# Three gate blocks of the first attention: silu through tanh, with GpSimd doing the multiply and the add

## The chip, the cores and the metric

The kernel runs on one core of one Trainium2 chip. The metric is the device time of one execution in microseconds (us). Engines are named as the profile names them: PE is the matrix engine (TensorE), PEld its weight loads, DVE the vector engine, ACT the scalar engine, POOL is GpSimd, SP the queue that issues most transfers.

## The reference, cut to what matters

The whole is a small network on 256 tokens of width 1024: a first attention layer, then two further blocks with a dense and a mixture-of-experts feed-forward. The change lies in the first attention only:

```python
q, kv, g, z = split_cols(h @ w_in, [NSA_WIDTH, 6 * NSA_KV_WIDTH, 3 * H, 3 * NSA_WIDTH])
gates = jax.nn.sigmoid(g).reshape(B, S, 3, H, 1)
zs = jax.nn.silu(z).reshape(B, S, 3, H, dh)
...
o = jnp.stack([o_cmp, o_slc, o_win], axis=2)      # compressed, selected, window attention
y = jnp.sum(gates * o * zs, axis=2).reshape(B, S, NSA_WIDTH)
return y @ w_out
```

z is 3 x 1024 columns wide. silu(v) = v * sigmoid(v) = 0.5 * (v * tanh(v / 2) + v).

## The kernel before, in words

Every engine has its own instruction stream, written out by hand; semaphores order them. Weights arrive by DMA (SP queue) in units of 128x2048 words into six buffers `raw`. Each unit is split in two halves of 128x1024: ACT copies a half to the rounded part `whi` (L743, L752), DVE subtracts to get the rest `wlo` (L1207, L1216), and PE multiplies with three products: data high x weight high (L1889), data low x weight high (L1890), data high x weight low (L1894). `whi` and `wlo` have three buffers each, so the splitting runs up to four halves ahead of PE, in this stage.

z is computed in six blocks n = 0 to 5 of 512 columns: blocks 0, 1 gate the compressed attention, 2, 3 the selected one, 4, 5 the window one. A block is four quarters on PE (`z_half(4n)` to `z_half(4n+3)`, L2061), of 12 matmuls of 128x512, into two PSUM banks, one for each of two tiles of 128 rows. When it is done ACT writes silu(z) from the banks to the SBUF tile `zt`, one instruction for each row tile (`z_silu`, L902 to L910), and increments `z_done`. PE waits for that before it starts a next block in the same banks (L2069). DVE then multiplies the attention's output by it and adds to `y` (`z_product`, L1380: L1387 for n below 2, else L1389 and L1390).

From block 2 on this is woven with 16 steps of attention by the list `NSA_ORDER` (L2539 to L2551), which the streams of PE, ACT and DVE all walk. In slot s stand: attention step s on every engine; in slots 5, 9, 13, 17 ("y", 2 to 5) on DVE, behind step s; in slots 3, 7, 11, 15 ("s", 2 to 5) `z_silu` on ACT; then ("z", 8 + s), a quarter of z on PE, a half unit of splitting on ACT. On DVE the half unit's splitting stands directly behind the attention step, ahead of ("y", n).

One attention step s (four heads): on PE the product p x v of step s - 2 (L2134), the scores of step s (L2148) and the transposes of the probabilities of step s - 1 (L1853). On DVE four instructions that add the bias and take the maximum (L1352, reading PSUM and the SBUF tile `bias`), a scaling of 4 columns (L1356), and in odd steps reciprocals (L1369), a 128x8 product of two SBUF tiles (L1373) and the scaled output (L1375). On ACT a copy of the transposed probabilities (L927), then four exponentials (L934), which PE's transposes of the next slot wait for. Step s + 4 repeats step s; four slots hold one z block.

ACT's functions come in tables; where the next function is not in the table that is loaded, the trace has an ACT_TABLE_LOAD ahead of it, put there automatically. GpSimd (L637 on) does no arithmetic in this stage: it issues two transfers (L659 behind L658, and L661 behind `logits_done` 16). Its only arithmetic on large tiles is at L702 and L705, much later.

Of the kernel before, what the change touches and what calls it, by code (L numbers as in the profile page):

```python
# [15 lines left out]
P = 128  # L16
# [101 lines left out]
def build(nc, t, out):  # L118
# [31 lines left out]
    with ExitStack() as ctx:  # L150
# [38 lines left out]
        with ExitStack() as nsa:  # L189
# [13 lines left out]
            vs = sb("vs", [P, 2, NT, NG * DH], scope=nsa)  # L203
            cbias = sb("cbias", [P, NT, NH, NC_], scope=nsa)
            cmpw = sb("cmpw", [P, CB + 6 * DH], scope=nsa)
# [3 lines left out]
            kcT = sb("kcT", [P, NG * NC_], scope=nsa)  # L209
            gate = sb("gate", [P, NT, 3 * NH], scope=nsa)  # L210
            cst = sb("cst", [P, 3, NT * NH], scope=nsa)
            grow = sb("grow", [P, NT, NH], scope=nsa)
# [18 lines left out]
            gateT = vs[0:3 * NH, 0, 0, :]  # L231
            fold = cst[:].rearrange("p a n -> p (a n)")[:, 0:NG * NC_]
            y = tok
# [87 lines left out]
        first_half_loaded = sem("first_half_loaded")  # L321
        warm_set = sem("warm_set")
        unit_loaded = [sem(f"unit_loaded{s}", 16 * UNITS_ROUND // RAW) for s in range(RAW)]
# [39 lines left out]
        xt_loaded = [sem(f"xt_loaded{half}") for half in range(2)]  # L363
        eps_set = sem("eps_set")
        windows_done = sem("windows_done")
# [42 lines left out]
        exp_done = sem("exp_done")  # L408
        z_done = sem("z_done")
        yh_done = sem("yh_done")  # L410
# [32 lines left out]
        p_early_loaded = sem("p_early_loaded")  # L443
        p_early_split_high = sem("p_early_split_high")
        p_early_split_low = sem("p_early_split_low")
        p_early_copied = sem("p_early_copied")
        hcT_made = sem("hcT_made")
        fold_set = sem("fold_set")
        gate_pad_set = sem("gate_pad_set")
        gate_turned = sem("gate_turned")  # L450
# [186 lines left out]
        def _(pool):  # L637
            def small(semaphore, dst, src):
                pool.dma_start(dst, src).then_inc(semaphore, 16)

            pool.memset(epst[:], EPS).then_inc(eps_set, 1)
            pool.memset(tinyt, TINY).then_inc(eps_set, 1)
            pool.memset(whi[:, U["gate"] % SPL, KD * 3 * NH:KD * 3 * NH + P - 3 * NH].bitcast(F32), 0.0).then_inc(gate_pad_set, 1)
            pool.memset(wlo[:, U["gate"] % SPL, KD * 3 * NH:KD * 3 * NH + P - 3 * NH].bitcast(F32), 0.0).then_inc(gate_pad_set, 1)
# [3 lines left out]
            small(cmp_loaded, cmpw[:], t["c_cmp"])  # L648

# [63 lines left out]
        def _(act):  # L713
# [125 lines left out]

            act.wait_ge(eps_set, 2)  # L840
            AC(st[:, 60:61], epst[:, 0:1], ACT.Copy)
# [60 lines left out]
            def z_silu(n):  # L902
                b = B["z"] + n
                act.wait_ge(half_used, g.through(b))
                if n:

                    act.wait_ge(z_used, n)
                for T in range(NT):
                    ins = AC(zt[:, T, :], ps[:, z_bank(n) + T, :], ACT.Silu, scale=factor(T))
                ins.then_inc(z_done, 1)  # L910

# [45 lines left out]
            act.wait_ge(p_early_loaded, 16)
            AC(p_early_high[:], p_early[:], ACT.Copy).then_inc(p_early_split_high, 1)
            split_to(U["nsa_out"] + 3)
# [228 lines left out]
        def _(dve):  # L1188
# [50 lines left out]

            V.memset(warm, 1.0).then_inc(warm_set, 1)  # L1240
# [14 lines left out]
            dve.wait_ge(tab_product, 2)  # L1255
            V.tensor_copy(cbias[:].rearrange("p t h c -> p t c h"),
                          ps[:, 5, 0:NT * NC_ * NH].rearrange("p (t c h) -> p t c h", t=NT, c=NC_))\
# [6 lines left out]
            dve.wait_ge(con_loaded, 16)  # L1264
            V.tensor_tensor(fold, ident[:, 0:NG * NC_], ident[:, CW:CW + NG * NC_], ALU.add).then_inc(fold_set, 1)
            dve.wait_ge(cmp_loaded, 16)
# [29 lines left out]
            dve.wait_ge(kcvc_product, 1)  # L1296
            V.tensor_copy(kcT[:], ps[:, 3, 0:NG * NC_]).then_inc(kcT_done, 1)
            for half in range(2):
# [7 lines left out]
            for j in range(2):  # L1306
                ins = V.tensor_tensor(
                    lc[:].rearrange("p t (i j) c -> p j t i c", j=2)[:, j],
                    ps[:, 4 + j, 0:NT * 8 * NC_].rearrange("p (t i c) -> p t i c", t=NT, i=8),
                    cbias[:].rearrange("p t (i j) c -> p j t i c", j=2)[:, j], ALU.add)  # L1310
            step(ins)
# [68 lines left out]
            def z_product(n):  # L1380

                br, half = n // 2, n % 2
                dve.wait_ge(z_done, n + 1)
                dve.wait_ge(o_evac, max(1, 2 * (n - 1) + 1))
                c = slice(half * NB, (half + 1) * NB)
                if br == 0:
                    V.tensor_tensor(y[:, :, c], zt[:], ob[:, :, c], ALU.mult).then_inc(z_used, 1)  # L1387
                else:
                    step(V.tensor_tensor(ob[:, :, c], zt[:], ob[:, :, c], ALU.mult))  # L1389
                    V.tensor_tensor(y[:, :, c], y[:, :, c], ob[:, :, c], ALU.add).then_inc(z_used, 1)  # L1390
                dve.wait_ge(z_used, n + 1)
# [22 lines left out]
            y_low_part(1)  # L1414
            dve.wait_ge(p_early_split_high, 1)
            V.tensor_tensor(p_early_low[:], p_early[:], p_early_high[:].bitcast(F32), ALU.subtract).then_inc(p_early_split_low, 1)
            split_to(U["nsa_out"] + 3)
# [430 lines left out]
        def _(pe):  # L1848
# [107 lines left out]

            pe.wait_ge(warm_set, 1)
            for _ in range(WARM):
# [18 lines left out]
            pe.wait_ge(high_done, 2 * U["gate"] + 2)  # L1977
            pe.wait_ge(gate_pad_set, 2)
            for k in range(KD):
# [73 lines left out]
            pe.wait_ge(banks_free[(B["cmp"]) % 2], g.freed(B["cmp"]))  # L2053
            pe.wait_ge(fold_set, 1)
            for kv in range(2):
                for j in range(2):
                    o = (kv * 2 + j) * NG * NC_
                    ins = mm(ps[:, 2, o:o + NG * NC_], hc[:, kv, j * P:(j + 1) * P], fold, start=True, stop=True)
            ins.then_inc(hc_turned, 1)

            def z_half(i):  # L2061

                n = i // 4
                if i == 4:
# [53 lines left out]
            def att(i):  # L2118

                if i >= 2:  # L2120
# [67 lines left out]
            pe.wait_ge(p_early_split_low, 1)  # L2188
            products(U["p0"], 2, NB, tile_of(p_early_high), tile_of(p_early_low), 0,
# [350 lines left out]
for _slot in range(18):  # L2540
# [138 lines left out]
```

## Time and profile before

| | us |
|---|---|
| three runs: median (lowest to highest) | 1726.53 (1726.35 to 1727.39) |
| the profiled execution, its own time | 1728.23 |
| its span (first to last instruction) | 1726.1 |
| PE busy | 1710.5 |
| DVE busy | 1378.9 |
| ACT busy | 1241.1 |
| POOL busy | 43.5 |
| the attention stage of the change | 118 to 212 in the span |

The page and the rows give times from the start of the span. The profiled execution took 1728.23 us, of which 2.1 lie around the span; the median of the runs is 1.70 below it. A group of the trace is named by line, engine and operation, with the tiles it writes and reads; an arrow `<-` ahead of a line names what ended the idle time before it. The granted clock of PE is 0.998 of full over the execution.

### The profile page before, as it was taken

Reading aid. Unit: us, or ns where it says so; the run is one execution under the profiler, and the core shown is the slowest. Engines: PE = TensorE matmul, PEld = TensorE weight load, DVE = VectorE, ACT = ScalarE, POOL = GpSimd, SP = SyncE. Lnnn points to the kernel's source line nnn. Section 1 sums busy time; section 2 is a strip of 40 time slices with the busy share of each in tenths; the row PEclk is TensorE's granted clock in tenths of the full one; section 3 lists DMA queues with packets and bytes.
Section 4 is the critical chain, followed back from the end, with each engine's and each line's share of the span. In section 5 each row is a group of like instructions: output and inputs, shape, how many; then the busy total and the mean of one; then the engine's idle time right before and its main releaser. Section 6 shows DMA issues by size and latency. Waiting matters only on the chain.

```text
span 1726.1 us, 25308 instructions
## 1 busy us (share of the span) xinstructions
PE 1710.5 (99%) x8729; PEld 1441.7 (84%) x8729; DVE 1378.9 (80%) x1621; ACT 1241.1 (72%) x1566; POOL 43.5 (3%) x37
## 2 busy tenths in 40 slices
PE   9999999999999999999999999999999999999998
PEld 7878879898888879888888888888888888888886
DVE  5666676777774576789899898899898998988995
ACT  6657765655553565788787887887888878878875
POOL 0000000000000000000000000000000000001401
PEclk9999999999999999999999999999999999999999
DMA  9942244359646454389999999999999999999993
GB/s 327 339 182 99 92 172 177 122 209 419 250 180 230 143 193 168 108 344 370 377 390 372 379 392 365 382 392 368 391 377 377 392 372 377 387 369 386 387 353 123
DMA packets 76940, 510.51 MB, mean 296 GB/s; under 512 B 8311, under 2 KB 8439, under 8 KB 19664
## 3 DMA queue, kind: packets, MB, share of 16 engines
q1 hardware_dynamic: 70384, 484.17, 73.0%
q0 software_dynamic: 6496, 25.52, 4.5%
q8 instruction: 39, 0.64, 0.1%
q14 instruction: 21, 0.17, 0.0%
HBM read 485.02 MB, written 24.64 MB: 295 GB/s over the span
## 4 chain that ended last, share of the span: by engine, by line
PE 93%; DVE 2%; DMA 2%; ACT 1%; issue 1%; POOL 0%; SPq 0%; POOLq 0%; DVEq 0%; ACTq 0%
PE ps L1889 23%; PE ps L1894 23%; PE ps L1890 23%; PE ps L2254 6%; PE ps L1853 4%; PE ps L2261 3%; PE ps L2239 1%; PE ps L2232 1%; PE ps L2233 1%; PE ps L2134 1%; DVE wlo L1207 1%; DMA raw<-in_w_fixed_dram 1%; PE ps L1874 1%; PE ps L1878 1%; PE ps L1882 1%
## 5 line engine op out<-in xcount | busy, mean ns | idle before, releaser
L1207 DVE TENSOR_TENSOR wlo<-raw,whi 128x1024 fp32r<-128x1024 f32 x890 | 1032.9, 1223 | 130.5 <-ACT whi L743 129.9
L743 ACT ACTIVATE whi<-raw 128x1024 fp32r<-128x1024 f32 x890 | 887.7, 1056 | 115.4 <-PE ps L1894 90.8
L1889 PE MATMUL ps<-whi,xgh 128*128 128x512 f32 x896 | 353.5, 395 | 0.8 <-DVE xgl L1819 0.8
L1890 PE MATMUL ps<-whi,xgl 128*128 128x512 f32 x896 | 348.9, 389 | 0.0
L1894 PE MATMUL ps<-wlo,xgh 128*128 128x512 f32 x896 | 276.5, 390 | 0.9 <-DVE wlo L1207 0.9
L1894 PEld LDWEIGHTS ps<-wlo,xgh 128*128 128x128 f32 x896 | 168.1, 188 | 36.8 <-DVE wlo L1207 1.3
L1889 PEld LDWEIGHTS ps<-whi,xgh 128*128 128x128 f32 x896 | 168.3, 188 | 34.6 <-issue 1.0
L1890 PEld LDWEIGHTS ps<-whi,xgl 128*128 128x128 f32 x896 | 168.4, 188 | 33.4
L1889 PE MATMUL ps<-whi,mTh 128*128 128x512 f32 x448 | 175.9, 393 | 0.0
L1890 PE MATMUL ps<-whi,mTl 128*128 128x512 f32 x448 | 174.4, 389 | 0.0
L1894 PE MATMUL ps<-wlo,mTh 128*128 128x512 f32 x448 | 138.0, 389 | 0.0
L1889 PE MATMUL ps<-whi,xx 128*128 128x512 f32 x320 | 129.5, 405 | 0.2
L1890 PE MATMUL ps<-whi,xx 128*128 128x512 f32 x320 | 125.0, 391 | 0.0
L2254 PE MATMUL ps<-xx,whi 128*128 128x512 f32 x416 | 104.4, 393 | 0.0
L1894 PEld LDWEIGHTS ps<-wlo,mTh 128*128 128x128 f32 x448 | 84.1, 188 | 17.7
L1889 PEld LDWEIGHTS ps<-whi,mTh 128*128 128x128 f32 x448 | 84.1, 188 | 17.0
L1890 PEld LDWEIGHTS ps<-whi,mTl 128*128 128x128 f32 x448 | 84.2, 188 | 17.0
L1026 ACT ACTIVATE gt<-ps 128x512 f32<-128x512 f32 x56 | 33.6, 600 | 78.4 <-PE ps L1894 78.3
L2254 PEld LDWEIGHTS ps<-xx,whi 128*128 128x128 f32 x416 | 74.9, 189 | 13.4
L1894 PE MATMUL ps<-wlo,xx 128*128 128x512 f32 x320 | 85.7, 390 | 0.0
L1889 PEld LDWEIGHTS ps<-whi,xx 128*128 128x128 f32 x320 | 60.2, 188 | 13.5 <-DVE xx L1617 1.4
L1894 PEld LDWEIGHTS ps<-wlo,xx 128*128 128x128 f32 x320 | 60.1, 188 | 12.8
(378 smaller groups left out, 1970.3 us busy)
## 6 DMA issues: line engine op xcount, KB each, us to landing
raw<-in_w_moe_dram SPq DMA_DIRECT2D x336, 1024.0 KB, 7.1
raw<-in_w_fixed_dram SPq DMA_DIRECT2D x111, 1024.0 KB, 5.1
tokens_scratch<-zeros POOLq DMA_DIRECT2D x1, 8704.0 KB, 45.5
y_scratch<-zeros POOLq DMA_DIRECT2D x2, 2304.0 KB, 57.3
y_scratch<-yo SPq DMA_DIRECT2D x18, 256.0 KB, 7.0
xin<-tokens_scratch SPq DMA_DIRECT2D x8, 512.0 KB, 7.7
raw<-in_w_fixed_dram SPq DMA_DIRECT2D x6, 512.0 KB, 4.1
bias_scratch<-revb POOLq DMA_DIRECT2D x1, 3072.0 KB, 37.7
```

Of the source, the lines that this page charges most:

```text
L743: AC(whi[:, v % SPL, c], raw[:, v % RAW, c], ACT.Copy).then_inc(high_done, 1)
L1026: AC(gt[:, 0, :], ps[:, pair(b), :], ACT.Silu).then_inc(banks_free[b % 2], 1)
L1207: V.tensor_tensor(wlo[:, v % SPL, c], raw[:, v % RAW, c], whi[:, v % SPL, c].bitcast(F32), ALU.subtract).then_inc(low_done, 1)
L1853: return nc.tensor.transpose(dst, src, ident if idn is None else idn)
L1874: mm(o, hi(k0 + k, T), wh[:, k, :], start=first and k == 0, stop=False)
L1878: mm(o, hi(k0 + k, T), wl[:, k, :], start=False, stop=False)
L1882: ins = mm(o, lo(k0 + k, T), wh[:, k, :], start=False, stop=last and k == nk - 1)
L1889: mm(o, hi(k0 + k, T), wh[:, k, :], start=first and k == 0, stop=False)
L1890: mm(o, lo(k0 + k, T), wh[:, k, :], start=False, stop=False)
L1894: ins = mm(o, hi(k0 + k, T), wl[:, k, :], start=False, stop=last and k == nk - 1)
L2254: mm(ps[:, wide(b) + c, :], wh[:, k, c * P:(c + 1) * P], xx[:, kk].rearrange("p a n -> p (a n)"), start=kk == 0, stop=False, skip_group_ch ...
L2261: ins = mm(ps[:, wide(b) + c, 0:S], wl[:, k, c * P:(c + 1) * P], xh[:, kk, :], start=False, stop=kk == KD - 1, skip_group_check=True)
```

## The change

Blocks 2, 3 and 4 of z get another way to silu. ACT now copies them out of their banks, scaled, to `zt` (one instruction for each row tile, as before, but `Copy`, and each increments the semaphore by itself). One slot later (list entry "h" in slots 4, 8 and 12, behind the splitting) ACT computes tanh(zt / 2) of both row tiles in one 128x1024 instruction into `z_tanh`. GpSimd multiplies it by `zt` and adds `zt`, two 128x1024 instructions; the factor 0.5 goes into DVE's product, which becomes a `scalar_tensor_tensor` (for n = 5 with factor 1.0). DVE's `z_product(n)` for these blocks waits for GpSimd. `z_tanh` lies over `cbias`, `cmpw`, `kcT` and `cst`, which are dead by then and are made one tensor for it. Blocks 0, 1 and 5 keep `Silu`.

On PE the first quarter of blocks 3, 4, 5 (`z_half` 12, 16, 20) takes its high-weight matmuls row tile by row tile, and waits for the copy of the first row tile ahead of the first and for that of the second ahead of the second. Some semaphores are merged into others (`warm_set` and `fold_set` into `vector_set`; `eps_set` and `gate_pad_set` into `const_set`; the two of `p_early` into `yh_done` and `yl_done`).

```diff
+Z_BY_TANH = (2, 3, 4)
...
+            cmp_rest = sb("cmp_rest", [P, n_cbias + n_cmpw + n_kcT + 3 * NT * NH], scope=nsa)
...
+            z_tanh = cmp_rest[:, 0:NT * NB].rearrange("p (t n) -> p t n", t=NT)
...
@@ gpsimd
             small(postg_loaded, postg[:], t["post_norm_gain"][0:1].broadcast_to([P, D]))
+            for n in Z_BY_TANH:
+
+                pool.wait_ge(z_tanh_done, n - 1)
+                pool.tensor_tensor(z_tanh, z_tanh, zt[:], ALU.mult).then_inc(z_gated, 1)
+                pool.wait_ge(z_gated, 2 * n - 3)
+                pool.tensor_tensor(zt[:], z_tanh, zt[:], ALU.add).then_inc(z_gated, 1)
             pool.wait_ge(logits_done, 16)
...
@@ scalar
                 for T in range(NT):
-                    ins = AC(zt[:, T, :], ps[:, z_bank(n) + T, :], ACT.Silu, scale=factor(T))
-                ins.then_inc(z_done, 1)
+                    AC(zt[:, T, :], ps[:, z_bank(n) + T, :], ACT.Copy if n in Z_BY_TANH else ACT.Silu, scale=factor(T))\
+                        .then_inc(z_copied, 1)
+
+            def z_tanhs(n):
+
+                act.wait_ge(z_copied, 2 * n + 2)
+                AC(z_tanh, zt[:], ACT.Tanh, scale=0.5).then_inc(z_tanh_done, 1)
...
+                elif kind == "h":
+                    z_tanhs(i)
...
@@ vector
-                dve.wait_ge(z_done, n + 1)
+                if n in Z_BY_TANH:
+                    dve.wait_ge(z_gated, 2 * n - 2)
+                else:
+                    dve.wait_ge(z_copied, 2 * n + 2)
...
-                    step(V.tensor_tensor(ob[:, :, c], zt[:], ob[:, :, c], ALU.mult))
+                    step(V.scalar_tensor_tensor(out=ob[:, :, c], in0=zt[:], scalar=0.5 if n in Z_BY_TANH else 1.0, in1=ob[:, :, c], op0=ALU.mult,
+                                                op1=ALU.mult))
...
@@ tensor
+            def z_first_half(u, outs, free, n_free):
+
+                wh, wl = split_view(u, KU, NB)
+                ks = range(KU // 2)
+                pe.wait_ge(high_done, g.at(high_done, 2 * u + 1))
+                for T, o in enumerate(outs):
+                    if T:
+                        pe.wait_ge(free, n_free)
+                    for k in ks:
+                        mm(o, X[0](k, T), wh[:, k, :], start=k == 0, stop=False)
+                        mm(o, X[1](k, T), wh[:, k, :], start=False, stop=False)
+                pe.wait_ge(low_done, g.at(low_done, 2 * u + 1))
+                for k in ks:
+                    for T, o in enumerate(outs):
+                        ins = mm(o, X[0](k, T), wl[:, k, :], start=False, stop=False)
+                ins.then_inc(half_used, 1)
...
-                    pe.wait_ge(z_done, 1 if n == 2 else n)
+                    pe.wait_ge(z_copied, 2 if n == 2 else 2 * n - 1)
                 u = i // 2
+                if i % 4 == 0 and i >= 12:
+                    z_first_half(U["z"] + u, [ps[:, z_bank(n) + T, :] for T in range(NT)], z_copied, 2 * n)
+                    return
...
@@ NSA_ORDER
         NSA_ORDER.append(("z", 8 + _slot))
+    if _slot in (4, 8, 12):
+        NSA_ORDER.append(("h", 1 + _slot // 4))
```

## Rows read from the trace of the kernel before

**Rows 1.** The page, part 1: busy time of each engine.

```profile
PE 1710.5 (99%) x8729; PEld 1441.7 (84%) x8729; DVE 1378.9 (80%) x1621; ACT 1241.1 (72%) x1566; POOL 43.5 (3%) x37
```

**Rows 2.** The chain that ended last, 118 to 212 us, by line.

```profile
by line: PE ps L2134 22.1%; PE ps L1889 14.8%; PE ps L1890 14.7%; PE ps L1894 14.6%; PE ps L1853 13.6%; PE ps L2148 13.2%; ACT sg L934 1.5%; ACT L934 1.4%; DVE pT L1361 1.3%; PE ps L1874 1.0%; PE ps L1878 1.0%; PE ps L1882 0.7%; issue 0.4%
```

**Rows 3.** The stretches view: busy us (and instructions) of PE, PEld, DVE, ACT, POOL; clock; DMA.

```profile
165.00:188.00 23.00, 23.00 (x157) 19.72 (x155) 14.48 (x50) 18.28 (x46) 0.00 (x0) 1.00 0.21 71
```

**Rows 4.** The waits of PE, 60 to 240 us: total, times, longest.

```profile
PE ps L2134 <- DVE pT L1361: 0.4, 1, 0.4
```

**Rows 5.** Line view of L909 and L934: min/median/max ns, first and last start.

```profile
L909 ACT ACTIVATE zt<-ps,st x12: 680/684/690, 105.0 to 205.8; 128x512 f32<-128x512 f32 x12
...
L909 ACT ACT_TABLE_LOAD  x5: 1283/1283/1283, 103.7 to 203.9; - x5
...
L934 ACT ACT_TABLE_LOAD  x4: 1283/1283/1283, 117.9 to 185.6; - x4
```

**Rows 6.** Timeline of PE: start, us, engine, line, op.

```profile
131.36 1.09 PE L1853 MATMUL ps<-con,sg 128*128 128x128 f32 x8
...
137.52 1.09 PE L1853 MATMUL ps<-con,sg 128*128 128x128 f32 x8
...
154.18 1.09 PE L1853 MATMUL ps<-con,sg 128*128 128x128 f32 x8
```

**Rows 7.** Timeline of ACT, 132 to 154 us; idle time before in brackets.

```profile
132.49 1.03 ACT L927 ACTIVATE pT<-ps 128x1024 f32<-128x1024 f32 x1 [1.53 <-PE ps L1853]
...
133.41 0.50 ACT L934 ACTIVATE sg<-sg,ast 128x256 f32<-128x256 f32 x1
...
135.50 1.28 ACT L909 ACT_TABLE_LOAD   x1
...
141.24 0.40 ACT L934 ACTIVATE sg<-sg,ast 128x128 f32<-128x128 f32 x1
...
142.79 1.04 ACT L752 ACTIVATE whi<-raw 128x1024 fp32r<-128x1024 f32 x1
...
151.26 0.51 ACT L934 ACTIVATE sg<-sg,ast 128x256 f32<-128x256 f32 x1 [1.05 <-DVE ast L1356]
...
153.16 0.19 ACT L934 ACTIVATION_READ_ACCUMULATOR sg<-sg,ast 128x1 f32 x1
```

**Rows 8.** Line views: durations of a 128x1024 activation and a three-operand DVE instruction.

```profile
L1004 ACT ACTIVATE gt<-gt x7: 1061/1063/1064, 363.6 to 498.3; 128x1024 f32<-128x1024 f32 x7
...
L1441 DVE SCALAR_TENSOR_TENSOR h<-ob,st,h x8: 477/480/483, 234.6 to 237.4; 128x256 f32<-128x256 f32 x8
```

**Rows 9.** POOL's one two-input instruction: timeline of POOL.

```profile
1608.23 7.39 POOL L702 TENSOR_SCALAR y_low<-y_low,gk 128x1024 f32<-128x1024 f32 x2 [5.77 <-DMA y_low<-y_scratch,rowy]
...
1615.70 5.47 POOL L705 TENSOR_TENSOR h<-h,y_low 128x2048 f32<-128x2048 f32 x1
```

**Rows 10.** DVE beside it: line view of L1207 for 1615.4 to 1621.5 us; timeline.

```profile
L1207 DVE TENSOR_TENSOR wlo<-raw,whi x2: 1211/3425/5639, 1615.5 to 1616.6; 128x1024 fp32r<-128x1024 f32 x2
...
1608.54 0.69 DVE L1507 TENSOR_TENSOR mTl<-ps,mTh 128x512 fp32r<-128x512 f32 x1 [0.63 <-ACT mTh L1017]
```

**Rows 11.** Timeline of DVE, 144 to 152 us.

```profile
144.76 0.17 DVE L1356 TENSOR_SCALAR ast<-ast 128x4 f32<-128x4 f32 x1
...
145.11 0.17 DVE L1373 TENSOR_TENSOR grow<-grow,gate 128x8 f32<-128x8 f32 x1
...
145.92 1.22 DVE L1216 TENSOR_TENSOR wlo<-raw,whi 128x1024 fp32r<-128x1024 f32 x1
...
147.05 1.22 DVE L1389 TENSOR_TENSOR ob<-zt,ob 128x1024 f32<-128x1024 f32 x1
...
149.56 0.42 DVE L1352 CUSTOM_DVE_ANT_0 sg<-ps,bias 128x256 f32<-128x256 f32 x1
```

**Rows 12.** From the last exponential to PE's transposes: timeline.

```profile
120.62 0.19 ACT L934 ACTIVATION_READ_ACCUMULATOR sg<-sg,ast 128x1 f32 x1
...
120.86 0.66 PE L1853 MATMUL ps<-con,sg 128*128 128x128 f32 x4
```

More of the change, by code:

```diff
@@ L203, in build @@
             vs = sb("vs", [P, 2, NT, NG * DH], scope=nsa)
-            cbias = sb("cbias", [P, NT, NH, NC_], scope=nsa)
-            cmpw = sb("cmpw", [P, CB + 6 * DH], scope=nsa)
+            n_cbias, n_cmpw, n_kcT = NT * NH * NC_, CB + 6 * DH, NG * NC_
+            cmp_rest = sb("cmp_rest", [P, n_cbias + n_cmpw + n_kcT + 3 * NT * NH], scope=nsa)
+            cbias = cmp_rest[:, 0:n_cbias].rearrange("p (t h c) -> p t h c", t=NT, h=NH)
+            cmpw = cmp_rest[:, n_cbias:n_cbias + n_cmpw]
+            kcT = cmp_rest[:, n_cbias + n_cmpw:n_cbias + n_cmpw + n_kcT]
+            cst = cmp_rest[:, n_cbias + n_cmpw + n_kcT:].rearrange("p (a n) -> p a n", a=3)
+            z_tanh = cmp_rest[:, 0:NT * NB].rearrange("p (t n) -> p t n", t=NT)
             pos2 = cmpw[:, 0:CB].rearrange("p (a m) -> p a m", a=2)
@@ L208, in build @@
             w2v = cmpw[:, CB + 4 * DH:].rearrange("p (j d) -> p j d", j=2)
-            kcT = sb("kcT", [P, NG * NC_], scope=nsa)
             gate = sb("gate", [P, NT, 3 * NH], scope=nsa)
-            cst = sb("cst", [P, 3, NT * NH], scope=nsa)
             grow = sb("grow", [P, NT, NH], scope=nsa)
@@ L231, in build @@
             gateT = vs[0:3 * NH, 0, 0, :]
-            fold = cst[:].rearrange("p a n -> p (a n)")[:, 0:NG * NC_]
+            fold = cst.rearrange("p a n -> p (a n)")[:, 0:NG * NC_]
             y = tok
@@ L321, in build @@
         first_half_loaded = sem("first_half_loaded")
-        warm_set = sem("warm_set")
+        vector_set = sem("vector_set")
         unit_loaded = [sem(f"unit_loaded{s}", 16 * UNITS_ROUND // RAW) for s in range(RAW)]
@@ L363, in build @@
         xt_loaded = [sem(f"xt_loaded{half}") for half in range(2)]
-        eps_set = sem("eps_set")
+        const_set = sem("const_set")
         windows_done = sem("windows_done")
@@ L408, in build @@
         exp_done = sem("exp_done")
-        z_done = sem("z_done")
+        z_copied = sem("z_copied")
+        z_tanh_done = sem("z_tanh_done")
+        z_gated = sem("z_gated")
         yh_done = sem("yh_done")
@@ L443, in build @@
         p_early_loaded = sem("p_early_loaded")
-        p_early_split_high = sem("p_early_split_high")
-        p_early_split_low = sem("p_early_split_low")
         p_early_copied = sem("p_early_copied")
         hcT_made = sem("hcT_made")
-        fold_set = sem("fold_set")
-        gate_pad_set = sem("gate_pad_set")
         gate_turned = sem("gate_turned")
@@ L639, in small @@
                 pool.dma_start(dst, src).then_inc(semaphore, 16)
[L641 to L644, printed above, removed]
+            pool.memset(epst[:], EPS).then_inc(const_set, 1)
+            pool.memset(tinyt, TINY).then_inc(const_set, 1)
+            pool.memset(whi[:, U["gate"] % SPL, KD * 3 * NH:KD * 3 * NH + P - 3 * NH].bitcast(F32), 0.0).then_inc(const_set, 1)
+            pool.memset(wlo[:, U["gate"] % SPL, KD * 3 * NH:KD * 3 * NH + P - 3 * NH].bitcast(F32), 0.0).then_inc(const_set, 1)
             pool.wait_ge(unit_loaded[1], 16)
@@ L647, in _ @@
             small(con_loaded, con[:, FIRST:], t["small"][:, FIRST:])
-            small(cmp_loaded, cmpw[:], t["c_cmp"])
+            small(cmp_loaded, cmpw, t["c_cmp"])
             pool.wait_ge(rev_ready, 1)
@@ L837, in evac_scaled @@
                 ins.then_inc(banks_free[b % 2], blocks)
-            act.wait_ge(eps_set, 2)
+            act.wait_ge(const_set, 2)
             AC(st[:, 60:61], epst[:, 0:1], ACT.Copy)
@@ L957, in _ @@
             act.wait_ge(p_early_loaded, 16)
-            AC(p_early_high[:], p_early[:], ACT.Copy).then_inc(p_early_split_high, 1)
+            AC(p_early_high[:], p_early[:], ACT.Copy).then_inc(yh_done, 1)
             split_to(U["nsa_out"] + 3)
@@ L1238, in router_columns @@
                 ins.then_inc(router_x_dve, 1)
-            V.memset(warm, 1.0).then_inc(warm_set, 1)
+            V.memset(warm, 1.0).then_inc(vector_set, 1)
             for half in range(2):
@@ L1255, in _ @@
             dve.wait_ge(tab_product, 2)
-            V.tensor_copy(cbias[:].rearrange("p t h c -> p t c h"),
+            V.tensor_copy(cbias.rearrange("p t h c -> p t c h"),
                           ps[:, 5, 0:NT * NC_ * NH].rearrange("p (t c h) -> p t c h", t=NT, c=NC_))\
@@ L1264, in _ @@
             dve.wait_ge(con_loaded, 16)
-            V.tensor_tensor(fold, ident[:, 0:NG * NC_], ident[:, CW:CW + NG * NC_], ALU.add).then_inc(fold_set, 1)
+            V.tensor_tensor(fold, ident[:, 0:NG * NC_], ident[:, CW:CW + NG * NC_], ALU.add).then_inc(vector_set, 1)
             dve.wait_ge(cmp_loaded, 16)
@@ L1296, in _ @@
             dve.wait_ge(kcvc_product, 1)
-            V.tensor_copy(kcT[:], ps[:, 3, 0:NG * NC_]).then_inc(kcT_done, 1)
+            V.tensor_copy(kcT, ps[:, 3, 0:NG * NC_]).then_inc(kcT_done, 1)
             for half in range(2):
@@ L1309, in _ @@
                     ps[:, 4 + j, 0:NT * 8 * NC_].rearrange("p (t i c) -> p t i c", t=NT, i=8),
-                    cbias[:].rearrange("p t (i j) c -> p j t i c", j=2)[:, j], ALU.add)
+                    cbias.rearrange("p t (i j) c -> p j t i c", j=2)[:, j], ALU.add)
             step(ins)
@@ L1414, in _ @@
             y_low_part(1)
-            dve.wait_ge(p_early_split_high, 1)
-            V.tensor_tensor(p_early_low[:], p_early[:], p_early_high[:].bitcast(F32), ALU.subtract).then_inc(p_early_split_low, 1)
+            dve.wait_ge(yh_done, 3)
+            V.tensor_tensor(p_early_low[:], p_early[:], p_early_high[:].bitcast(F32), ALU.subtract).then_inc(yl_done, 1)
             split_to(U["nsa_out"] + 3)
@@ L1954, in turn_rows @@
                         ins.then_inc(h_turned, 1)
-            pe.wait_ge(warm_set, 1)
+            pe.wait_ge(vector_set, 1)
             for _ in range(WARM):
@@ L1977, in _ @@
             pe.wait_ge(high_done, 2 * U["gate"] + 2)
-            pe.wait_ge(gate_pad_set, 2)
+            pe.wait_ge(const_set, 4)
             for k in range(KD):
@@ L2053, in _ @@
             pe.wait_ge(banks_free[(B["cmp"]) % 2], g.freed(B["cmp"]))
-            pe.wait_ge(fold_set, 1)
+            pe.wait_ge(vector_set, 2)
             for kv in range(2):
@@ L2125, in att @@
                     if k == 0:
-                        pe.wait_ge(z_done, 2)
+                        pe.wait_ge(z_copied, 4)
                     if k % 2 == 0:
@@ L2179, in _ @@
                         if i == 0:
-                            pe.wait_ge(z_done, 6)
+                            pe.wait_ge(z_copied, 12)
                         else:
@@ L2187, in _ @@
             pe.wait_ge(yl_done, 2)
-            pe.wait_ge(p_early_split_low, 1)
+            pe.wait_ge(yl_done, 3)
             products(U["p0"], 2, NB, tile_of(p_early_high), tile_of(p_early_low), 0,
```

## The prediction

> **What bounds the kernel now.** I read the page's busy times first: PE is busy for 99% of the span, the others for 80% and less [rows 1]. A matmul's end is modelled, so a high share alone proves little; the question for a change in one stage is who ends the waits there. The chain of waits for 118 to 212 us is made of PE's own lines: all but some 5% [rows 2]. Of the rest, the two shares of L934 (1.5% and 1.4%) are the exponentials of step 0 and their table load, behind z_silu(1), which the change leaves as it is; L1361 is the DVE copy at slot 16, also left. The stretches view has PE busy for 23.00 of 23.00 us at clock 1.00 in one whole period of four slots, ACT for 18.28 and DVE for 14.48 [rows 3]. The list of PE's waits has a single one in this stage, 0.4 us behind L1361 [rows 4]. So here PE is the bound, nothing that ACT or DVE do faster can give more than about 0.4 us, and they cost time only once they make PE wait. The loads of this stage use 0.21 of the DMA engines [rows 3].
>
> Periods repeat every 22.8 us, so I work out block 2 (slots 3 to 7, 132 to 155 us) and take it three times, for n = 2, 3, 4.
>
> **The change, part by part.**
>
> *Table loads.* Silu and Exp lie in different tables: L909 has 5 loads, L934 has 4, of 1.283 us each [rows 5]. With Copy in place of Silu for three blocks the three loads ahead of L909 and the three that bring Exp back go, 7.7 us of ACT, if tanh needs none of its own. No row shows a tanh. From below it costs no load; from above the same two loads for each block as Silu did. No row decides it; I take the lower end, as the only other function that ACT runs between exponentials here, Copy, needs no load, and keep the upper end as rival 3. The Trainium skill (ScalarE: Activation LUTs, section Table sets: the hidden batching unit) lists tanh in the set whose anchor is exp, so by it there is no load; no run shown here tests that. All this saving lies on ACT, which PE does not wait for: 0 us on the path.
>
> *The copies* take what Silu took, 0.684 us for each row tile, since the 0.684 of L909 is that of any scaled evacuation of this form; 0 on the path. They start at 135.50, where the load stood [rows 5, 7].
>
> *Row tiles one behind the other on PE.* The same 8 + 4 matmuls of the same shape, with the same weight loads; waits that are satisfied sooner than z_done was, and PE did not wait for that one [rows 4]. 0 us either way; bounds 0 and the 0.4 us that PE waits at all.
>
> *Merged semaphores.* Each is incremented by an engine whose order already puts the event there. Of the waits on them none stands in this stage but the last two of `p_early`, behind the same instruction as before: 0 us.
>
> *Tanh* is one 128x1024 activation; the nearest row is Silu of that size, 1.06 us [rows 8]. When does it end? ACT's copy of step 3's probabilities starts 1.13 us after PE's transposes do (131.36 to 132.49), so at 137.52 + 1.13 = 138.65; exponentials start 0.92 later (132.49 to 133.41): 139.57; four of them take 1.55 (141.24 to 142.79): 141.12; the half unit 1.04: 142.16; tanh 1.06: **143.22** [rows 6, 7].
>
> *GpSimd.* The nearest row is L705, two SBUF inputs, 128x2048, 5.47 us [rows 9]. It was recorded from 1615.70 on, but the half unit on DVE that began at 1615.48 took its normal 1.21, to 1616.69, and the next one took 5.64 instead of 1.21 [rows 10]. I read this so: a DVE instruction with two SBUF inputs and a POOL instruction with two exclude each other. POOL waited for the first, worked from 1616.69 to 1621.17, 4.48 us, and the second DVE one was held for 4.43 us. For 1024 columns that is 2.24 us, from above 5.47 / 2 = 2.73, from below the 1.22 that DVE takes for the size [rows 11]. I take 2.24. With 0.08 us from one POOL instruction to the next (7.39 from 1608.23 to 1615.70) and as much for the handover, say 0.1 each: first 143.3 to 145.55, second, behind the small L1373 that slips in for 0.17, 145.75 to **148.0** [rows 9, 11].
>
> *DVE,* the queue in which the new wait stands. Before, its half unit began at 145.92 and z_product(2) at 147.05, 1.13 later [rows 11]. Now the half unit has two SBUF inputs and is ready while POOL's add runs: it is held until 148.0, and z_product(2) begins at 148.0 + 1.13 = 149.13, 2.08 us late. The three-operand form adds a little: 0.48 us for 256 columns [rows 8], where two operands at 1.03 ns a column (1.22 for 1024) would be some 0.42; I take 0.06, from below 0, from above 0.5 (were each column dearer). Queued behind it is attention step 6 on DVE (149.56 [rows 11]), now 2.14 us late. ACT's exponentials of step 6 wait for just that (idle 1.05 behind L1356), so they end 2.14 us later than 153.35 (153.16 + 0.19). PE's transposes at 154.18 need them. From an exponential's end to PE's start there are 0.05 us (120.62 + 0.19 = 120.81 to 120.86), so the slack was 154.18 - 0.05 - 153.35 = 0.78 us [rows 6, 7, 12]. PE waits 2.14 - 0.78 = **1.36 us**.
>
> This wait is not given back: PE has no other idle time in the period, and the later steps are released by PE itself. What is late next is step 7 on DVE, by some 0.2 us, with more slack than that. Two more periods: 3 x 1.36 = 4.1 us. The transfer that stands behind the new loop in POOL's queue (L661) waits for step 15's logits, which come two steps after block 4's product; 0 us.
>
> *Sum:* against the profiled execution 1728.23 + 4.1 = 1732.3; the median of the runs is 1.70 below that execution, so 1726.53 + 4.1 = **1730.6 us**. With 2.73 for each POOL instruction PE waits 2.34 each time, 7.0 in all.
>
> **The rivals.**
>
> *1. POOL is in time, so no slowdown.* If the exclusion of L705 is not one of the whole instruction at this size, DVE's half unit runs as before and z_product starts when POOL ends, at 148.0: 0.95 + 0.06 late, less 0.78 of slack leaves 0.23, three times 0.7 us: 1727.2. If POOL takes 1.6 us or less for each instruction (146.7 in all, the point from which it decides: 146.7 + 1.13 = 147.83 = 147.05 + 0.78), PE does not wait at all: 1726.5. For it: ACT, freed of the loads, may reach tanh earlier than I add up. Against it: the held 5.64 us [rows 10].
>
> *2. More of DVE is held.* L1356 stands at 144.76, within POOL's multiply. No row shows such a scaling beside POOL; a DVE instruction with one SBUF input and one from PSUM was not held there (0.69 at 1608.54 beside L702 [rows 9, 10]). If it is held until 145.55, L1373 comes at 145.9, finds POOL's add running and waits to 147.9; z_product follows 1.94 later (145.11 to 147.05 [rows 11]) at 149.84, 2.85 late with the 0.06; PE waits 2.07, three times 6.2: 1732.7. The Trainium skill (SBUF — State Buffer, section Who interferes with whom) says that a tensor_scalar from SBUF to SBUF can use both port pairs and then does contend with GpSimd; it bears on this rival, and the trace of before neither shows nor excludes it.
>
> *3. Tanh needs its own table.* Then its end moves by 1.28 us, and all behind it: 1.36 + 1.28 = 2.64, three times 7.9: 1734.4 [rows 5].
>
> *4. A gain.* It would need PE to have waited for Silu, and the list of its waits has no such entry [rows 4]; at most 0.4 us.
>
> **How the numbers follow.** About 0.2% (3.5 us) is what a measurement of this kernel can tell from no change. The forecast has 0.45, its own range 1729.5 to 1733 (bounds of POOL's duration nearer the lower one), four fifths of it above 1730.0; rival 1 0.31, rival 2 0.17, rival 3 0.05, rival 4 0.02. Slower: 0.36 + 0.17 + 0.05 = 0.58; within 0.2%: 0.09 + 0.30 = 0.39; faster 0.03, mostly for what I overlook. The range runs from 1726.5, below which lie part of rival 1 and rival 4, to 1734.0, above which lie rival 3 and POOL's upper bound.
>
> **What would show it.** In the changed kernel: no table load at L909 but for n = 0 and 5, and tanh without one; tanh ending near 143.2; two POOL instructions of about 2.3 us; the DVE half unit behind step 5 lasting some 2.8 instead of 1.22; PE waiting three times 1.4 us for the exponentials, at its transposes in slots 7, 11 and 15. If POOL ends before 146.7, or the half unit keeps its 1.22, I am wrong towards no change; if L1356 or L1373 stretch to over 0.5 us, towards rival 2; a wait of PE anywhere else would mean that I followed the wrong queue.

## The result, and the profile after

The changed kernel takes 1734.65 us (median of 6 runs, 1733.23 to 1736.24), the kernel before 1726.44 in the same comparison (6 runs, 1725.74 to 1727.39): ratio 1.0048, interval 1.0039 to 1.0058, so 8.2 us slower. The forecast was 1730.6 in a range that ended at 1734.0: the direction is right, the size twice too small. The profiled execution of the changed kernel took 1734.05 us, span 1731.9.

The list of PE's waits, 60 to 250 us (who waited for whom: total, times, longest), has a new head against [rows 4]:

```profile
PE ps L1872 <- ACT sg L947: 5.8, 3, 1.9
...
PE ps L2173 <- DVE pT L1376: 0.4, 1, 0.4
```

L1872 are the transposes (L1853 before), L947 the exponentials (L934). The timeline of PE shows the three waits where the prediction put them, in slots 7, 11 and 15:

```profile
156.16 1.09 PE L1872 MATMUL ps<-con,sg 128*128 128x128 f32 x8 [1.93 <-ACT sg L947]
...
180.97 1.10 PE L1872 MATMUL ps<-con,sg 128*128 128x128 f32 x8 [1.91 <-ACT sg L947]
...
207.38 1.09 PE L1872 MATMUL ps<-con,sg 128*128 128x128 f32 x8 [1.93 <-ACT sg L947]
```

The transposes of slot 7 started at 154.18 before [rows 6]; now at 156.16, 1.98 later, where the forecast had 1.36. On ACT, table loads and tanh (line views and timeline), beside [rows 5, 8]:

```profile
L917 ACT ACTIVATE zt<-ps,st x12: 667/680/688, 105.0 to 213.4; 128x512 f32<-128x512 f32 x12
...
L917 ACT ACT_TABLE_LOAD  x2: 1283/1283/1283, 103.7 to 211.5; - x2
...
L923 ACT ACTIVATE cmp_rest<-zt x3: 1041/1047/1047, 142.0 to 193.3; 128x1024 f32<-128x1024 f32 x3
...
142.05 1.04 ACT L923 ACTIVATE cmp_rest<-zt 128x1024 f32<-128x1024 f32 x1
```

L917 has 2 loads instead of 5 (blocks 0 and 5), tanh none: it ended at 143.09, forecast 143.22. Then POOL, against the estimate from [rows 9]:

```profile
143.17 2.39 POOL L665 TENSOR_TENSOR cmp_rest<-cmp_rest,zt 128x1024 f32<-128x1024 f32 x1 [28.73 <-ACT cmp_rest L923]
...
145.64 2.38 POOL L667 TENSOR_TENSOR zt<-cmp_rest,zt 128x1024 f32<-128x1024 f32 x1
...
167.99 2.39 POOL L665 TENSOR_TENSOR cmp_rest<-cmp_rest,zt 128x1024 f32<-128x1024 f32 x1 [19.98 <-ACT cmp_rest L923]
```

2.39 and 2.38 us where I had taken 2.24, ending at 148.02 (forecast 148.0). So far every step holds. The timeline of DVE, against [rows 11], is where it parts:

```profile
144.75 0.84 DVE L1371 TENSOR_SCALAR ast<-ast 128x4 f32<-128x4 f32 x1
...
145.50 0.23 DVE L1384 RECIPROCAL grow<-ast 128x4 f32<-128x4 f32 x2
...
145.76 2.27 DVE L1388 TENSOR_TENSOR grow<-grow,gate 128x8 f32<-128x8 f32 x1
...
148.07 0.69 DVE L1390 TENSOR_TENSOR ob<-ps,grow 128x512 f32<-128x512 f32 x1
...
148.68 1.22 DVE L1231 TENSOR_TENSOR wlo<-raw,whi 128x1024 fp32r<-128x1024 f32 x1
...
149.81 1.22 DVE L1407 SCALAR_TENSOR_TENSOR ob<-zt,ob 128x1024 f32<-128x1024 f32 x1
...
152.33 0.42 DVE L1367 CUSTOM_DVE_ANT_0 sg<-ps,bias 128x256 f32<-128x256 f32 x1
```

L1371 is the scaling (L1356 before), L1388 the 128x8 product (L1373), L1231 the half unit (L1216), L1407 the gate's product (L1389). The scaling of four columns, 0.17 us of work, lasts 0.84: it ends at 145.59, when POOL's multiply does (145.56). So the 128x8 product comes at 145.76, after POOL's add has begun at 145.64, and lasts 2.27, to the add's end. The half unit behind it keeps 1.22. The gate's product begins at 149.81, 2.76 late, and step 6 at 152.33 instead of 149.56, 2.77 late; less the slack of 0.78 that is 1.99, and PE's transposes are 1.98 late.

Second, the stretches view shows what no case of mine had, a granted clock of PE that falls (columns as in [rows 3]):

```profile
142.00:165.00 23.00, 21.07 (x142) 17.90 (x142) 17.05 (x50) 14.54 (x38) 4.76 (x2) 1.00 0.21 84
...
165.00:188.00 23.00, 21.09 (x130) 17.80 (x128) 14.81 (x40) 14.27 (x40) 4.76 (x2) 0.93 0.21 69
...
181.00:182.00 1.00, 1.00 (x9) 1.00 (x10) 0.90 (x7) 0.87 (x1) 0.00 (x0) 1.00 0.96 229
...
183.00:184.00 1.00, 1.00 (x4) 0.81 (x3) 0.73 (x1) 1.00 (x5) 0.00 (x0) 0.50 0.19 78
...
184.00:185.00 1.00, 1.00 (x4) 0.72 (x4) 0.00 (x0) 1.00 (x6) 0.00 (x0) 0.50 0.00 0
...
186.00:187.00 1.00, 1.00 (x10) 0.94 (x8) 0.00 (x0) 0.55 (x1) 0.00 (x0) 1.00 0.00 0
```

Behind the second wait PE works at 0.50, the lower of its two levels (1.2 GHz), from about 182 to 186 us, having stood idle for 1.91 until 180.97. A 128x512 matmul then starts 0.43 us after the last (182.86 to 183.29) instead of 0.23, and the distance from one POOL multiply to the next grows from 24.82 (143.17 to 167.99) to 26.39 (to 194.38): 1.57 us more. By the end of the stage, at the DVE copy of slot 16, the changed kernel is 7.6 us behind (213.9 against 206.3): 3 x 2.0 + 1.6.

### The profile page after: what moved, and what is told of

Read it like the earlier page. It is cut to its first block, busy times and chain, and to the rows that moved or that the text cites. A ratio compares the mean times of both kernels' runs of the same rounds, so it can differ in the third digit from the quotient of the medians.

```text
span 1731.9 us, 25311 instructions
## 1 busy us (share of the span) xinstructions
PE 1712.1 (99%) x8729; PEld 1442.4 (83%) x8729; DVE 1386.6 (80%) x1621; ACT 1235.7 (71%) x1563; POOL 57.8 (3%) x43
## 4 chain that ended last, share of the span: by engine, by line
PE 92%; DVE 3%; ACT 2%; DMA 1%; issue 1%; SPq 0%; POOL 0%; ACTq 0%; DVEq 0%
PE ps L1908 22%; PE ps L1913 22%; PE ps L1909 22%; PE ps L2293 6%; PE ps L1872 3%; PE ps L2300 3%; PE ps L2278 1%; PE ps L2271 1%; PE ps L2272 1%; PE ps L1893 1%; PE ps L1901 1%; PE ps L1897 1%; DVE wlo L1222 1%; PE ps L2173 1%; PE ps L2408 1%
## 5 line engine op out<-in xcount | busy, mean ns | idle before, releaser
L1908 PE MATMUL ps<-whi,xx 128*128 128x512 f32 x308 | 125.3, 407 | 0.2
L1909 PE MATMUL ps<-whi,xx 128*128 128x512 f32 x308 | 121.2, 393 | 0.0
```

The costliest lines, as they stand in the source:

```text
L1908: mm(o, hi(k0 + k, T), wh[:, k, :], start=first and k == 0, stop=False)
L1909: mm(o, lo(k0 + k, T), wh[:, k, :], start=False, stop=False)
```

## The experiments

All compare with runs of the kernel before on the same chip. Theory H: DVE's instructions with two SBUF inputs, and the scaling from SBUF to SBUF, are held while POOL's two-input instructions run (the runs show which instructions are held and until when, not the path in the chip that they share). Theory W: the new wait in DVE's queue costs by itself. Theory R: some of it comes from the rest of the change.

### The hold without the wait

```diff
-                pool.tensor_tensor(zt[:], z_tanh, zt[:], ALU.add).then_inc(z_gated, 1)
+                pool.tensor_tensor(z_tanh, z_tanh, zt[:], ALU.add).then_inc(z_gated, 1)
...
-                if n in Z_BY_TANH:
-                    dve.wait_ge(z_gated, 2 * n - 2)
-                else:
-                    dve.wait_ge(z_copied, 2 * n + 2)
+                dve.wait_ge(z_copied, 2 * n + 2)
...
+                if n - 1 in Z_BY_TANH:
+                    act.wait_ge(z_gated, 2 * (n - 1) - 2)
```

> The changed kernel, but DVE does not wait for GpSimd and does not use its result (the gate of the three blocks is half of z; GpSimd's two instructions run at the same place on the same tiles and write only z_tanh). Theory H (the instructions of DVE that need the shared way to SBUF are held while GpSimd works): L1371 lasts 0.84, L1388 2.3 as in the changed kernel, PE waits three times 2.0 us, time 1733 to 1736, the same as the changed kernel. Theory W (the new wait in DVE's queue is what costs): no hold counts, PE waits under 0.3 us each time, 1726 to 1728.

Measured: 1734.15 us against 1726.38, ratio 1.0044 (1.0030 to 1.0057), as slow as the changed kernel. Its DVE and PE rows are those of the changed kernel:

```profile
144.00 0.84 DVE L1373 TENSOR_SCALAR ast<-ast 128x4 f32<-128x4 f32 x1
...
145.01 2.29 DVE L1390 TENSOR_TENSOR grow<-grow,gate 128x8 f32<-128x8 f32 x1
...
PE ps L1871 <- ACT sg L949: 5.8, 3, 1.9
```

The wait for GpSimd's result costs nothing: when the held instructions are through, POOL has long ended. Theory W falls.

### Neither hold nor wait

```diff
-            for n in Z_BY_TANH:
...
-                pool.tensor_tensor(zt[:], z_tanh, zt[:], ALU.add).then_inc(z_gated, 1)
...
-                if n in Z_BY_TANH:
-                    dve.wait_ge(z_gated, 2 * n - 2)
-                else:
-                    dve.wait_ge(z_copied, 2 * n + 2)
+                dve.wait_ge(z_copied, 2 * n + 2)
...
+                if n - 1 in Z_BY_TANH:
+                    act.wait_ge(z_tanh_done, n - 2)
```

> The changed kernel with GpSimd's two instructions and DVE's wait for them left out (the gate of the three blocks is half of z); copies, tanh, the order of row tiles, the three-operand product stay. If all the cost comes from GpSimd's instructions: within 0.5 us of the kernel before, no wait of PE for L947's exponentials, granted clock 0.998. Theory R (the rest, ACT's or PE's new order, costs part of it): 1 us or more above the kernel before.

Measured: 1726.55 against 1726.38, ratio 1.0000 (0.9991 to 1.0009); PE's waits in the stage are those of before. And with Silu kept for all blocks, so that only PE's order, the semaphore for each row tile and the three-operand product remain:

```diff
-Z_BY_TANH = (2, 3, 4)
+Z_BY_TANH = ()
...
-    if _slot in (4, 8, 12):
+    if False:
```

> The changed kernel with Silu kept for all blocks: what is left of the change is PE's row tile order in z_half 12, 16, 20, the semaphore for each row tile and the three-operand product. Within 0.3 us of the kernel before (PE does not wait for the copies in either), table loads as before.

Measured: 1726.11 against 1726.28, ratio 0.9999 (0.9990 to 1.0008). Theory R falls, as neither kernel is slower than the one before, and so does a gain from the 7.7 us of table loads, as the first of them has lost these loads and is no faster.

### The wait without the hold, and a longer one

```diff
-                pool.tensor_tensor(z_tanh, z_tanh, zt[:], ALU.mult).then_inc(z_gated, 1)
-                pool.wait_ge(z_gated, 2 * n - 3)
-                pool.tensor_tensor(zt[:], z_tanh, zt[:], ALU.add).then_inc(z_gated, 1)
+                for i in range(5):
+                    pool.memset(z_tanh, 0.0).then_inc(z_gated, 1)
+                    pool.wait_ge(z_gated, 5 * (n - 2) + i + 1)
...
-                    dve.wait_ge(z_gated, 2 * n - 2)
+                    dve.wait_ge(z_gated, 5 * (n - 1))
```

> The changed kernel with GpSimd's two instructions replaced by five memsets of z_tanh of 0.96 us each (no SBUF input; the gate is half of z), DVE still waits for the last. GpSimd ends near 148.3 as before. Theory H: DVE's L1371, L1388 and half unit keep 0.17, 0.17 and 1.22; z_product begins near 148.3 instead of 147.05 and PE waits 1.3 - 0.8 = 0.5 us three times: 1727.5 to 1728.5, clock as before. Theory W: the wait costs what the change costs, 1733 or more.

Measured: 1727.64 against 1726.38 (1.0007; 0.9998 to 1.0016). The timeline of DVE, POOL and the waits of PE:

```profile
142.56 5.00 POOL L666 MEMSET cmp_rest<- 128x1024 f32 x5 [28.70 <-ACT cmp_rest L923]
...
144.16 0.40 DVE L1371 TENSOR_SCALAR ast<-ast 128x4 f32<-128x4 f32 x1
...
144.62 0.17 DVE L1388 TENSOR_TENSOR grow<-grow,gate 128x8 f32<-128x8 f32 x1
...
145.43 1.22 DVE L1231 TENSOR_TENSOR wlo<-raw,whi 128x1024 fp32r<-128x1024 f32 x1
...
147.60 1.23 DVE L1407 SCALAR_TENSOR_TENSOR ob<-zt,ob 128x1024 f32<-128x1024 f32 x1 [0.95 <-POOL cmp_rest L666]
...
PE ps L1872 <- ACT sg L947: 1.0, 3, 0.4
```

POOL is as busy (5.00 us), yet the 128x8 product and the half unit keep 0.17 and 1.22: a memset reads nothing. DVE waits 0.95 us for it in the open and PE 1.0 us in three times. The scaling takes 0.40 instead of 0.17. It too is held to the end of what POOL is doing, though that is a memset: the second of the five runs from 143.57 to 144.53, and the scaling ends at 144.56. The 128x8 product at 144.62 stands within the third (from 144.59) and is not held. So in these runs the two differ: the product was held by POOL's instructions that read SBUF and not by the memset, the scaling by both. With seven memsets:

```diff
-                for i in range(5):
+                for i in range(7):
...
-                    pool.wait_ge(z_gated, 5 * (n - 2) + i + 1)
+                    pool.wait_ge(z_gated, 7 * (n - 2) + i + 1)
...
-                    dve.wait_ge(z_gated, 5 * (n - 1))
+                    dve.wait_ge(z_gated, 7 * (n - 1))
```

> As e3_wait_only, with seven memsets instead of five: GpSimd ends 2.0 us later, so PE waits 0.35 + 2.0 = 2.35 us three times, 7.1 in all, with no instruction of DVE held. If the clock falls with PE's waits whatever their cause: falls to half in the stage as in the changed kernel, 1734 to 1737. If it falls only with GpSimd's two-input work: 1733.4, clock 0.998 and none in the stage.

Measured: 1736.75 against 1726.24 (1.0063; 1.0049 to 1.0076), 10.5 us.

```profile
PE ps L1872 <- ACT sg L947: 7.1, 3, 2.4
...
142.00:165.00 23.00, 20.67 (x133) 17.36 (x132) 12.75 (x45) 13.15 (x34) 6.69 (x7) 0.93 0.22 84
...
165.00:188.00 23.00, 20.62 (x134) 17.46 (x131) 13.98 (x46) 14.68 (x41) 6.68 (x7) 1.00 0.20 69
...
188.00:211.00 23.00, 20.62 (x136) 17.67 (x136) 14.03 (x50) 13.27 (x35) 7.22 (x8) 0.95 0.24 78
```

7.1 us of waits, and a clock of 0.93 and 0.95 in two of the three periods. No instruction of DVE is held by a two-input POOL instruction here: the clock falls with PE's waits of this length, not with GpSimd's work. 10.5 - 7.1 = 3.4 is two falls of 1.6 to 1.7.

### Which held instruction costs

The add left out:

```diff
-                pool.tensor_tensor(z_tanh, z_tanh, zt[:], ALU.mult).then_inc(z_gated, 1)
-                pool.wait_ge(z_gated, 2 * n - 3)
-                pool.tensor_tensor(zt[:], z_tanh, zt[:], ALU.add).then_inc(z_gated, 1)
+                pool.tensor_tensor(z_tanh, z_tanh, zt[:], ALU.mult).then_inc(z_gated, 2)
...
-                    step(V.scalar_tensor_tensor(out=ob[:, :, c], in0=zt[:], scalar=0.5 if n in Z_BY_TANH else 1.0, in1=ob[:, :, c], op0=ALU.mult,
+                    step(V.scalar_tensor_tensor(out=ob[:, :, c], in0=z_tanh if n in Z_BY_TANH else zt[:], scalar=0.5 if n in Z_BY_TANH else 1.0, in1=ob[:, :, c], op0=ALU.mult,
```

> The changed kernel with GpSimd's add left out (the gate of the three blocks is half of z tanh(z/2)); DVE waits for the multiply alone. Theory H: L1371 is held to the multiply's end (0.84), L1388 finds GpSimd idle and keeps 0.17, z_product begins 0.7 us late, inside the slack of 0.78: no wait of PE over 0.1 us, 1726 to 1727. If the first held instruction were what costs: PE waits, above 1730.

Measured: 1726.71 against 1726.24 (1.0002; 0.9993 to 1.0011), no wait of PE for the exponentials. The timeline of DVE:

```profile
144.14 0.91 DVE L1369 TENSOR_SCALAR ast<-ast 128x4 f32<-128x4 f32 x1
...
145.22 0.17 DVE L1386 TENSOR_TENSOR grow<-grow,gate 128x8 f32<-128x8 f32 x1
```

The 0.74 us by which the scaling is held lies inside the slack of 0.78. And the case of the forecast, in which the scaling is not held:

```diff
-                    V.tensor_scalar(ast_[:, i, 1, :], ast_[:, i, 0, :], -SC, None, ALU.mult)\
+                    V.tensor_reduce(ast_[:, i, 1, :], ast_[:, i, 0, :].unsqueeze(2), AX, ALU.max)\
```

> The changed kernel, with DVE's scaling L1371 (one SBUF input, SBUF output) replaced by a reduction over one element (bias without the factor, which cancels in the softmax), to see the case of the forecast, in which the scaling is not held. Theory H with the scaling as the first link: the reduction keeps under 0.3 us, L1388 is held to the end of the multiply (to about 145.6) and slips in ahead of the add; the half unit is held instead, PE waits three times 1.2 to 1.5 us, 3.6 to 4.5 in all, 1730 to 1731.5 plus what the clock takes. Rival: the reduction is held as well and nothing changes, three times 2.0.

Measured: 1730.35 against 1726.24 (1.0022; 1.0013 to 1.0031). The timeline of DVE and the waits of PE:

```profile
144.35 0.16 DVE L1371 TENSOR_REDUCE ast<-ast 128x4 f32<-128x4 f32 x1
...
144.71 0.48 DVE L1388 TENSOR_TENSOR grow<-grow,gate 128x8 f32<-128x8 f32 x1
...
145.83 2.88 DVE L1231 TENSOR_TENSOR wlo<-raw,whi 128x1024 fp32r<-128x1024 f32 x1
...
148.63 1.21 DVE L1407 SCALAR_TENSOR_TENSOR ob<-zt,ob 128x1024 f32<-128x1024 f32 x1
...
PE ps L1872 <- ACT sg L947: 3.3, 3, 1.1
```

The reduction keeps 0.16 us within POOL's multiply (142.78 to 145.16), the 128x8 product slips in ahead of the add (0.48), the half unit is held instead (2.88): the chain of the forecast, with 1.2 us for a block (POOL's multiplies are 24.0 apart instead of 22.8). The median of 1730.35 is close to the forecast's 1730.6, in part by luck: three times 1.2 is 3.6 of the 4.1 us, where the forecast had three times 1.36. The trace is that of the fastest of the eleven runs (1729.38) and does not show the rest. So the error of the chain on DVE comes down to one instruction of 0.17 us that was taken as not held.

### How the blocks add up

One block:

```diff
-Z_BY_TANH = (2, 3, 4)
+Z_BY_TANH = (2,)
...
-    if _slot in (4, 8, 12):
+    if _slot in (4,):
```

> The changed kernel with block 2 alone through tanh and GpSimd (blocks 3 and 4 keep Silu in ACT). Theory H, costs add up: PE waits once 2.0 us, 1728.4, clock 0.998 if one wait does not bring it down (in the changed kernel's trace it fell behind the second), 1730 if it does.

Two blocks:

```diff
-Z_BY_TANH = (2, 3, 4)
+Z_BY_TANH = (2, 3)
...
-    if _slot in (4, 8, 12):
+    if _slot in (4, 8):
```

> Blocks 2 and 3 through tanh and GpSimd, block 4 with Silu. Two waits of 2.0 us, 4.0, and a fall of the clock to half for 3.4 us, which takes 1.7 us, behind one of them as in the kernel with one block (then 1732.0), or behind each (1733.7). If the waits did not add up (later ones hidden by the first): under 1731.

Measured: one block 1729.99 against 1726.24 (1.0021; 1.0012 to 1.0030), two blocks 1731.91 against 1726.28 (1.0031; 1.0019 to 1.0043; single runs 1729.66 to 1734.28). The waits are 1.9 (one) and 3.9 (two). In the profile of one block the clock falls behind the very first wait; timeline of PE and the stretches around it:

```profile
155.80 1.14 PE L1872 MATMUL ps<-con,sg 128*128 128x128 f32 x8 [1.93 <-ACT sg L947]
...
157.59 0.63 PE L1908 MATMUL ps<-whi,xx 128*128 128x512 f32 x1
...
158.02 0.63 PE L1909 MATMUL ps<-whi,xx 128*128 128x512 f32 x1
...
161.08 1.89 PE L2173 MATMUL ps<-vs,pT 128*128 128x64 f32 x16
...
158.00:159.00 1.00, 1.00 (x4) 0.78 (x3) 0.56 (x1) 1.00 (x6) 0.00 (x0) 0.50 0.87 369
```

The quarter of z behind the transposes takes from 156.65 to 161.08, 4.43 us, where the changed kernel's first one, at full clock, took 2.85 (157.01 to 159.86). One block costs 2.0 + 1.6 = 3.6; measured 3.75. With two blocks 4.0 + 1.6 makes the median's 5.6, though the one profile, of a run of 1734.26, has a fall behind each of its two waits (7.2 us); with three blocks 6.0 + 1.6 = 7.6 or 6.0 + 3.2 = 9.2 bracket the 8.2.

Why runs of one kernel differ stays open. The six runs of two blocks spread over 4.6 us; of the changed kernel's runs the three with a mean clock of 0.997 took 1733.23 to 1734.05, the three with 0.996 took 1735.25 to 1736.24. That could be the number of falls in this stage, but each kernel has a trace of one run only, and the clock falls in another stage as well, in every kernel. From the trace of the kernel before, PE's waits and a stretch:

```profile
PE ps L2500 <- DVE sel L1769: 1.3, 1, 1.3
...
730.00:735.00 5.00, 4.94 (x20) 4.68 (x21) 3.75 (x27) 0.49 (x2) 0.00 (x0) 0.50 0.80 295
```

That fall stands behind a wait of 1.34 us that ends at 730.06, and its length differs from trace to trace: over 720 to 760 the clock is 0.91 in the kernel before and in the changed one, 0.96 in the kernel with one block and in the one where the scaling is not held. The runs of the kernel before have mean clocks of 0.997 to 0.999 too, and spread over 2 us.

### The same work in another place, and on another engine

Tanh one slot earlier, directly behind the copies, whole result:

```diff
         if _slot % 4 == 3:
             NSA_ORDER.append(("s", 2 + _slot // 4))
+            if _slot < 15:
+                NSA_ORDER.append(("h", 2 + _slot // 4))
         NSA_ORDER.append(("z", 8 + _slot))
-    if _slot in (4, 8, 12):
-        NSA_ORDER.append(("h", 1 + _slot // 4))
```

> The changed kernel, whole result, with tanh one slot earlier (directly behind the copies, ahead of the half unit of slots 3, 7, 11). GpSimd then works from about 137.8 to 142.6, where DVE has 3.5 us of idle time. Theory H: what is held is the scaling of step 4 and a half unit, both with slack over 2 us; PE never waits: 1726 to 1727.5, clock 0.998. If the hold hurts wherever it falls: above 1730. If ACT's order matters (the half unit 1 us later): PE waits at L1913 for it.

Measured: 1726.34 against 1726.38, ratio 1.0000 (0.9991 to 1.0009). Timelines of POOL and DVE:

```profile
137.40 2.39 POOL L665 TENSOR_TENSOR cmp_rest<-cmp_rest,zt 128x1024 f32<-128x1024 f32 x1 [23.34 <-ACT cmp_rest L923]
...
139.87 3.29 POOL L667 TENSOR_TENSOR zt<-cmp_rest,zt 128x1024 f32<-128x1024 f32 x1
...
138.20 1.62 DVE L1371 TENSOR_SCALAR ast<-ast 128x4 f32<-128x4 f32 x1
...
139.73 1.21 DVE L1231 TENSOR_TENSOR wlo<-raw,whi 128x1024 fp32r<-128x1024 f32 x1
```

The hold is there, longer than ever for the scaling (1.62), and this time POOL's add is the one that waits for DVE's half unit (3.29). But it falls where DVE had 3.5 us to spare, and costs nothing. And without GpSimd:

```diff
-                    dve.wait_ge(z_gated, 2 * n - 2)
+                    dve.wait_ge(z_tanh_done, n - 1)
+                    V.scalar_tensor_tensor(out=zt[:], in0=z_tanh, scalar=1.0, in1=zt[:], op0=ALU.add, op1=ALU.mult).then_inc(z_gated, 1)
+                    dve.wait_ge(z_gated, n - 1)
```

> The changed kernel, whole result, without GpSimd: DVE makes (tanh + 1) z in one three-operand instruction of 1.22 us ahead of its product. Nothing is held; attention step 6 on DVE is 1.22 us late, PE waits 1.22 - 0.78 = 0.44 us three times, 1.3 in all, 1727.7, no fall of the clock in the stage. If the length of DVE's queue does not matter as I read it: 1726.4.

Measured: 1727.62 against 1726.28 (1.0008; 0.9999 to 1.0017), PE waits 1.2 us in three times. The slack of 0.78 us, and that DVE's length of queue is what spends it, hold to 0.1 us. Neither version beats the kernel before, as nothing in this stage waits for ACT.

## Why the prediction was wrong

*What bounds the stage; no gain.* Right. Table loads fell by 7.7 us of ACT for nothing, PE's new order and the merged semaphores cost nothing (1726.11 and 1726.55 in the two kernels that isolate them), tanh needed no load of its own. The Trainium skill (ScalarE: Activation LUTs, section Table sets: the hidden batching unit) lists tanh beside exp, and the trace after agrees: no load at L923.

*Tanh, POOL's time.* Right: 143.09 for 143.22, 148.02 for 148.0. Small errors cancel: 0.14 more for each POOL instruction, but no 0.17 between the two, and tanh 0.13 earlier. The three-operand product takes 1.22, as the two-operand one did, so the 0.06 for it was nothing.

*The step that failed* is the one on DVE: "second, behind the small L1373 that slips in for 0.17", and with it that the scaling L1356 at 144.76 runs beside POOL's multiply. The scaling is held to 145.59, the 128x8 product behind it misses the gap between POOL's two instructions and is held for the whole add. That is rival 2, given a chance of 0.17, with 2.07 us of wait for a block; measured 1.98. Its sign, L1356 or L1373 over 0.5 us, came. I judged it by a row that did not bear on it: L1507, which was not held, reads one operand from SBUF and one from PSUM, while the scaling goes from SBUF to SBUF. The rule of the Trainium skill cited there (SBUF — State Buffer, section Who interferes with whom) says that such a scaling can contend with GpSimd and that a reduction does not, and the traces agree: 0.84 instead of 0.17, and 0.16 for a reduction in the same place.

*The missing term* is PE's clock. Rival 2 came to 1732.7; the measured time is 2.0 above it, and above my range. Waits of 1.9 us and more brought the clock to half for a while in each profile that has them (one fall in the changed kernel's and the one-block kernel's, two in three others), at 1.6 us each; waits of 1.1 us or less in this stage did not in the traces at hand (the case of the forecast, 3.3 us in three waits, clock 1.00 throughout the stage). The forecast priced PE's waits at their length alone. Why one wait of 1.93 us brings a fall and another of the same length does not, stays open.

*Rival 1* is excluded by the hold, rival 3 by the two loads that are left, rival 4 by all of the above.

## What to carry to other kernels

Work moved to GpSimd with two SBUF inputs is not only as late as its own duration: it stops DVE's instructions with two SBUF inputs, and a scaling from SBUF to SBUF, until its own end; a tiny instruction in the queue can be the one that is caught, and push the next into the second hold. Put it where DVE has idle time to spare, and check each DVE instruction in the stretch by its operands, not its size. Where PE is the bound, an idle time of some 2 us can cost more than itself, as the clock fell behind one or two of such waits in every trace that has them: ask for the clock in the stretches after a new wait, and look for the move that makes the wait disappear, not shorter.

## What the runs showed of the hardware

- POOL's two-input instruction on 128x1024 takes 2.38 us and holds DVE's two-input ones to its end (2.27 for a 128x8 product of 0.17); it waits in turn for one that runs (3.29).
- A DVE scaling of 128x4 from SBUF to SBUF is held as well (0.84, 0.91 and 1.62), and by a memset of POOL too, to the end of the one in flight (0.40), while the 128x8 product beside the memsets is not held (0.17); a reduction over one element of the same data is not held by POOL's multiply (0.16), nor are the bias instructions L1367, which read PSUM and SBUF (0.29 at 143.78, within POOL's multiply, as before).
- PE's clock fell to half for three to four us (0.50 from 157 to 160, 0.93 from 160 to 161 in the one-block kernel) after a single idle time of 1.93 us, and not after three of 1.1 us in this stage; behind two of the changed kernel's three waits of 1.9 it did not fall. In another stage of the kernel before it was 0.50 from 730 to 735, behind an idle time of 1.34 us that ends at 730.06.
